# The start of a two-layer decoder step: x's first two tiles loaded first, and the first group of units walked pair by pair over them

**Trace summary.** The page is one execution under the profiler, slowest core; times in us unless marked ns, Lnnn a source line. Parts: engine busy times, 40 slices in busy tenths (PEclk is TensorE's granted clock), DMA queues, the critical chain, the costliest instruction groups (busy, mean ns, idle before and its releaser), DMA issues.

```text
span 2867.1 us, 41046 instructions; the slowest of 8 cores (2863.1 to 2867.1 us)
## 1 busy us (share of the span) xinstructions
PE 2619.6 (91%) x14608; PEld 1246.9 (43%) x14608; DVE 1387.5 (48%) x2439; ACT 817.8 (29%) x1392; POOL 331.6 (12%) x498
## 2 busy tenths in 40 slices
PE   2999999874998999999999999998659989999997
PEld 1444444331444444444444444443225444444443
DVE  1442345777567353433353243466755654443426
ACT  2401013664444211011231101255545431101013
POOL 0000000233223000000000000022332310000000
PEclk8999999986999999999999999999779989999999
DMA  9130230022101631321212132000220134132203
GB/s 183 44 67 16 44 54 1 1 45 35 21 1 34 112 60 55 79 56 34 45 23 45 23 51 47 17 1 1 51 44 1 31 63 90 45 73 52 45 1 123
DMA packets 36598, 129.76 MB, mean 45 GB/s; under 512 B 8496, under 2 KB 8880, under 8 KB 28720
## 3 DMA queue, kind: packets, MB, share of 16 engines
q0 software_dynamic: 16640, 90.86, 18.6%
q1 hardware_dynamic: 19760, 36.27, 4.0%
HBM read 199.99 MB, written 17.98 MB: 76 GB/s over the span
## 4 chain that ended last, share of the span: by engine, by line
PE 81%; DVE 7%; ACT 4%; issue 4%; DMA 2%; POOL 1%; DVEq 0%; ACTq 0%; SPq 0%; POOLq 0%
PE ps L556 19%; PE ps L561 19%; PE ps L582 19%; PE ps L930 4%; PE ps L720 4%; PE ps L602 3%; PE ps L607 3%; PE ps L748 3%; PE ps L625 2%; DMA x<-xT 2%; PE ps L498 2%; DVE xn L1350 1%; DVE l_xc L1784 1%; DVE l_xc L1813 1%; PE ps L886 1%
## 5 line engine op out<-in xcount | busy, mean ns | idle before, releaser
L556 PE MATMUL ps<-xn,r 128*128 128x512 bf16 (+1 forms) x3040 | 614.7, 346 | 9.6 <-DVE xn L1350 7.1
L1373 DVE TENSOR_TENSOR f_h<-f_sg,ps 128x512 bf16<-128x512 f32 (+1 forms) x380 | 226.9, 598 | 810.6 <-PE ps L561 727.1
L561 PE MATMUL ps<-xn,r 128*128 128x512 bf16 (+1 forms) x3040 | 609.5, 344 | 0.0
L1016 ACT ACTIVATE f_sg<-ps 128x512 f32<-128x512 f32 (+1 forms) x380 | 199.1, 525 | 1260.9 <-PE ps L556 1140.0
L582 PE MATMUL ps<-f_h,f_r 128*128 128x512 bf16 (+1 forms) x3040 | 551.0, 344 | 1.1 <-DVE x L1392 0.9
L1392 DVE SCALAR_TENSOR_TENSOR x<-ps,x 128x512 f32<-128x512 f32 (+1 forms) x560 | 328.5, 600 | 211.9 <-PE ps L582 201.2
L556 PEld LDWEIGHTS ps<-xn,r 128*128 128x128 bf16 x3040 | 263.0, 99 | 300.2 <-issue 24.4
L561 PEld LDWEIGHTS ps<-xn,r 128*128 128x128 bf16 x3040 | 265.0, 98 | 288.0 <-issue 1.9
L582 PEld LDWEIGHTS ps<-f_h,f_r 128*128 128x128 bf16 x3040 | 261.0, 98 | 288.7 <-issue 1.7
L1350 DVE SCALAR_TENSOR_TENSOR xn<-x,vec,rs 128x512 bf16<-128x512 f32 (+1 forms) x240 | 157.2, 712 | 37.5 <-ACT rs L988 37.5
L720 PE MATMUL ps<-xn,r 128*128 128x512 bf16 (+1 forms) x640 | 139.7, 376 | 38.6 <-ACT t_h L1277 9.8
(11 more groups left out here) (203 smaller groups left out, 2357.1 us busy)
## 6 DMA issues: line engine op xcount, KB each, us to landing
r<-wgu POOLq DMA_DIRECT2D x44, 1024.0 KB, 15.7
f_r<-wdn POOLq DMA_DIRECT2D x44, 512.0 KB, 9.3
x<-xT SPq DMA_DIRECT2D x4, 2048.0 KB, 17.7
r<-win POOLq DMA_DIRECT2D x8, 1024.0 KB, 13.6
s_F<-sCT SPq DMA_DIRECT2D x16, 512.0 KB, 8.7
oCT<-s_F SPq DMA_DIRECT2D x16, 512.0 KB, 2.7
yT<-x SPq DMA_DIRECT2D x4, 2048.0 KB, 8.3
r<-wlr POOLq DMA_DIRECT2D x4, 1024.0 KB, 12.7
```

Source lines behind the costliest of these rows:

```text
L556: i = pe.e.matmul(pg[:, 0:n], lhsT=wt[:, kc, jj * 128:(jj + 1) * 128], rhs=xn[:, kc, c0:c0 + n], start=(kc == 0), stop=(kc == NKC - 1))
L561: i = pe.e.matmul(pu[:, 0:n], lhsT=wt[:, kc, 256 + jj * 128:256 + (jj + 1) * 128], rhs=xn[:, kc, c0:c0 + n], start=(kc == 0), stop=(kc == ...
L1016: act.e.activation(out=sg[u % 2][:, 0:n], in_=ps[(b0 + 2 * u) % 7][:, 0:n], func=AF.Silu).then_inc(act.done, act.tick("sg", l, f, g, u))
L1373: dve.e.tensor_tensor(out=hg[:, jl, c0:c0 + n], in0=sg[u % 2][:, 0:n], in1=ps[(b0 + 2 * u + 1) % 7][:, 0:n], op=ALU.mult).then_inc(dve.don ...
```

**Timings so far.**

| what | value |
|---|---|
| median of three runs | 2869.64 us (2868.97 to 2870.53) |
| profiled execution | 2868.19 us |
| its span, slowest core | 2867.1 us (8 cores: 2863.1 to 2867.1) |
| PE busy | 2619.6 us, 91% |
| DVE busy | 1387.5 us, 48% |
| ACT busy | 817.8 us, 29% |
| Silu (L1016) | mean 525 ns |
| gate product (L1373) | mean 598 ns |
| queue q0, weights: MB, share of 16 engines' span | 90.86, 18.6% |
| queue q1, x and the rest: MB, share of 16 engines' span | 36.27, 4.0% |
| chain that ended last, share by PE | 81% |

**Reference program.**

```python
def rmsnorm(x, g):
    xf = x.astype(jnp.float32)
    y = xf * lax.rsqrt(jnp.mean(xf * xf, axis=-1, keepdims=True) + EPS) * g.astype(jnp.float32)
    return y.astype(x.dtype)

def swiglu(x, w_gate, w_up, w_down):
    return (jax.nn.silu(x @ w_gate) * (x @ w_up)) @ w_down

def trunk(x, W, states):
    for l in range(DEPTH):
        x = x + 0.5 * swiglu(rmsnorm(x, W['g_ff1'][l]), W['w_ff1_gate'][l], W['w_ff1_up'][l], W['w_ff1_down'][l])
        ...
        mix, new_st = mixer(rmsnorm(x, W['g_mix'][l]), W, l, st)
        x = x + mix
        x = x + 0.5 * swiglu(rmsnorm(x, W['g_ff2'][l]), W['w_ff2_gate'][l], W['w_ff2_up'][l], W['w_ff2_down'][l])
        ...
    y = rmsnorm(x, W['g_final'])
    ...
```

**Patch.** SyncE asks for x's first tile and, without a wait, for the second in two halves; the third is asked for when the third weight piece has landed. GpSimd asks for the first three weight pieces when the first half of x's second tile has landed, and for all further weights when the third tile has landed. The norms of the first two tiles are made ahead of all units. The first group's first twelve units go pair by pair over tiles 0 and 1. The norm of tile 2 is placed at units 10 and 11: its square ahead of the Silu of unit 10, its norm sum behind unit 10, its root behind the Silu of unit 11, its eight multiplications behind the product of unit 11.

```diff
+    def units(l, f, g):
+
+        nj = 2 * len(GROUPS[f][g])
+        if (l, f, g) == (0, 0, 0):
+            return ([(t, j + i) for j in range(0, nj, 2) for t in (0, 1) for i in (0, 1)]
+                    + [(t, j) for t in range(2, NTL) for j in range(nj)])
+        return [(t, j) for t in range(NTL) for j in range(nj)]
+
+    def last_unit(l, f, g, t):
+
+        return max(u for u, (t_, j) in enumerate(units(l, f, g)) if t_ == t)
+
     def pe_ffn(l, f):
         if (l, f) == (0, 0):
             pe_norm((l, f), 0)
+            pe_norm((l, f), 1)
         if f == 1:
             heads_over(pe, l)
...
+            for u, (ti, jl) in enumerate(units(l, f, g)):
+                c0, n = TILES[ti]
+                jp, jj = pairs[jl // 2], jl % 2
+                wt = R8[w_gu(l, f, jp) % NR8]
+                pg, pu = ps[(b0 + 2 * u) % 7], ps[(b0 + 2 * u + 1) % 7]
+                if ti == 0:
+                    pe.wait_ge(*r8_has(w_gu(l, f, jp)))
+                if g == 0 and jl == 0:
+                    pe.wait_ge(dve.done, dve.at("xn", (l, f), ti))
...
+                if g == 0 and (l, f) == (0, 0) and ti + 1 < NTL and (ti > 1 and jl == 1 or u == 10):
+                    pe_norm((l, f), ti + 1)
...
             act.wait_ge(d_x[ti].done, 16)
+            if ti == 1:
+                act.wait_ge(d_x1b.done, 16)
...
-            act_square((l, f), 0)
-            act_root((l, f), 0)
+            for ti in (0, 1):
+                act_square((l, f), ti)
+                act_root((l, f), ti)
...
+                if g == 0 and (l, f) == (0, 0) and ti + 1 < NTL and (ti > 1 and jl == 0 or u == 10):
+                    act_square((l, f), ti + 1)
+                act.wait_ge(pe.done, pe.at("gate", l, f, g, u))
...
+                if g == 0 and (l, f) == (0, 0) and ti + 1 < NTL and (ti > 1 and jl == 2 or u == 11):
+                    act_root((l, f), ti + 1)
...
-            for kc in range(NKC):
-                dve_norm((l, f), 0, kc)
+            for ti in (0, 1):
+                for kc in range(NKC):
+                    dve_norm((l, f), ti, kc)
...
+                if u == 11 and (l, f, g) == (0, 0, 0):
+                    for kc in range(NKC):
+                        dve_norm((l, f), 2, kc)
+                if g == 0 and (l, f) == (0, 0) and 1 < ti < NTL - 1 and jl in (2, 3, 4):
+                    for kc in range(3 * (jl - 2), min(3 * (jl - 1), NKC)):
+                        dve_norm((l, f), ti + 1, kc)
...
+            if (l, f, g) == (0, 0, 0):
+                pool_items(NR8 - 1)
+                pool.e.dma_start(out=wrg[:], in_=wrg_d[0]).then_inc(d_wrg.done, d_wrg.tick())
+                pool.e.dma_start(out=wg[:], in_=wgt_d[0]).then_inc(d_wg.done, d_wg.tick())
             pool_items(w_gu(l, f, pairs[-1]) + NR8)
 
     def pool_program():
-        pool_items(0)
-        pool.wait_ge(d_x[0].done, 16)
-        pool_items(NR8 - 1)
-        pool.e.dma_start(out=wrg[:], in_=wrg_d[0]).then_inc(d_wrg.done, d_wrg.tick())
-        pool.e.dma_start(out=wg[:], in_=wgt_d[0]).then_inc(d_wg.done, d_wg.tick())
+        pool.wait_ge(d_x[1].done, 16)
+        pool_items(2)
+        pool.wait_ge(d_x[2].done, 16)
...
-            if ti >= 1:
+            if ti == 1:
+                sp.e.dma_start(out=x[:, 0:4, c0:c0 + n], in_=xT_d[:, 0:4, c0:c0 + n]).then_inc(d_x[ti].done, d_x[ti].tick())
+                sp.e.dma_start(out=x[:, 4:8, c0:c0 + n], in_=xT_d[:, 4:8, c0:c0 + n]).then_inc(d_x1b.done, d_x1b.tick())
+                continue
+            if ti == 2:
+                sp.wait_ge(*r8_has(2))
+            elif ti > 2:
                 sp.wait_ge(d_x[ti - 1].done, 16)
             sp.e.dma_start(out=x[:, :, c0:c0 + n], in_=xT_d[:, :, c0:c0 + n]).then_inc(d_x[ti].done, d_x[ti].tick())
```

More of the change, by code:

```diff
@@ L153, in _emit @@
     d_x = [slot(f"d_x{t}") for t in range(NTL)]
+    d_x1b = slot("d_x1b")
     d_y = [slot(f"d_y{t}") for t in range(NTL)]
@@ new lines, in pe_ffn @@
+            for u, (ti, jl) in enumerate(units(l, f, g)):
[7 more added lines that the diff above has]
+                    pe.wait_ge(dve.done, dve.at("xn", (l, f), ti))
+                pe.wait_ge(*ffn_freed(l, f, b0 + 2 * u))
+                for kc in range(NKC):
+                    i = pe.e.matmul(pg[:, 0:n], lhsT=wt[:, kc, jj * 128:(jj + 1) * 128],
+                                    rhs=xn[:, kc, c0:c0 + n], start=(kc == 0), stop=(kc == NKC - 1))
+                i.then_inc(pe.done, pe.tick("gate", l, f, g, u))
+                pe.wait_ge(*ffn_freed(l, f, b0 + 2 * u + 1))
+                for kc in range(NKC):
+                    i = pe.e.matmul(pu[:, 0:n], lhsT=wt[:, kc, 256 + jj * 128:256 + (jj + 1) * 128],
+                                    rhs=xn[:, kc, c0:c0 + n], start=(kc == 0), stop=(kc == NKC - 1))
+                i.then_inc(pe.done, pe.tick("up", l, f, g, u))
+                if ti == NTL - 1 and jj == 1:
+                    pe.note("used8", w_gu(l, f, jp))
+                if state_half(f, g, ti, jl) is not None:
+                    pe_state(l, state_half(f, g, ti, jl))
+                if g == 0 and (l, f) == (0, 0) and ti + 1 < NTL and (ti > 1 and jl == 1 or u == 10):
+                    pe_norm((l, f), ti + 1)
+                if g == 0 and (l, f) != (0, 0) and ti == 0 and jl < 2:
+                    pe_norm((l, f), 3 + jl)
@@ L574, in pe_ffn @@
             for ti, (c0, n) in enumerate(TILES):
-                pe.wait_ge(dve.done, dve.at("hg", l, f, g, ti * nj + nj - 1))
+                pe.wait_ge(dve.done, dve.at("hg", l, f, g, last_unit(l, f, g, ti)))
                 for m in range(NKC):
@@ L1001, in act_ffn @@
             b0 = ffn_base(l, f, g)
[L1002 to L1019, removed]
+            for u, (ti, jl) in enumerate(units(l, f, g)):
+                n = TILES[ti][1]
+                if g == 0 and (l, f) == (0, 0) and ti + 1 < NTL and (ti > 1 and jl == 0 or u == 10):
+                    act_square((l, f), ti + 1)
+                act.wait_ge(pe.done, pe.at("gate", l, f, g, u))
+                if u >= 2:
+                    act.wait_ge(dve.done, dve.at("hg", l, f, g, u - 2))
+                elif g > 0:
+                    act.wait_ge(dve.done, dve.at("hg", l, f, g - 1, 2 * len(GROUPS[f][g - 1]) * NTL - 2 + u))
+                elif f == 1:
+                    act.wait_ge(dve.done, dve.at("ht", l, NTL - 1, NTU - 2 + u))
+                elif l > 0:
+                    act.wait_ge(dve.done, dve.at("hg", l - 1, 1, LASTG, 2 * len(GROUPS[1][LASTG]) * NTL - 2 + u))
+                act.e.activation(out=sg[u % 2][:, 0:n], in_=ps[(b0 + 2 * u) % 7][:, 0:n], func=AF.Silu).then_inc(
+                    act.done, act.tick("sg", l, f, g, u))
+                if g == 0 and (l, f) == (0, 0) and ti + 1 < NTL and (ti > 1 and jl == 2 or u == 11):
+                    act_root((l, f), ti + 1)
         if f == 1:
@@ L1361, in dve_ffn @@
             b0 = ffn_base(l, f, g)
[L1362 to L1385, removed]
@@ new lines, in dve_ffn @@
+            for u, (ti, jl) in enumerate(units(l, f, g)):
+                c0, n = TILES[ti]
+                if f == 1 and g == 0 and u == 0:
+                    heads_over(dve, l)
+                dve.wait_ge(act.done, act.at("sg", l, f, g, u))
+                dve.wait_ge(pe.done, pe.at("up", l, f, g, u))
+                if g > 0:
+                    dve.wait_ge(pe.done, pe.at("down", l, f, g - 1, ti * NKC + NKC - 1))
+                elif f == 0 and l > 0:
+                    dve.wait_ge(pe.done, pe.at("down", l - 1, 1, LASTG, ti * NKC + NKC - 1))
+                dve.e.tensor_tensor(out=hg[:, jl, c0:c0 + n], in0=sg[u % 2][:, 0:n],
+                                    in1=ps[(b0 + 2 * u + 1) % 7][:, 0:n], op=ALU.mult).then_inc(
+                    dve.done, dve.tick("hg", l, f, g, u))
+                if f == 1 and g == 1 and u == 0:
+                    dve_state_v(l, 0)
+                if state_half(f, g, ti, jl) is not None:
+                    dve_state(l, state_half(f, g, ti, jl))
+                if u == 11 and (l, f, g) == (0, 0, 0):
+                    for kc in range(NKC):
+                        dve_norm((l, f), 2, kc)
+                if g == 0 and (l, f) == (0, 0) and 1 < ti < NTL - 1 and jl in (2, 3, 4):
+                    for kc in range(3 * (jl - 2), min(3 * (jl - 1), NKC)):
+                        dve_norm((l, f), ti + 1, kc)
+                if g == 0 and f == 1 and ti < 2:
+                    for kc in range(2 * jl, 2 * jl + 2):
+                        dve_norm((l, f), 3 + ti, kc)
```

**Effect.** The edit saved 0.62% of the run time.

| what | before | with the change |
|---|---|---|
| median of the runs | 2869.64 us | 2852.87 us |
| ratio to before, 95% interval | | 0.9938 [0.9924, 0.9952] |
| span of the slowest core, profiled execution | 2867.1 us | 2850.5 us |
| PE busy | 2619.6 us | 2621.4 us |
| the eight cores' spans | 2863.1 to 2867.1 | 2847.2 to 2850.5 |

The kernel is 16.8 us faster by the medians of the table.

The account below looks back on a forecast made before the run. The prediction took TensorE's waits for data at the start as the bound: tile 2 would begin near 79.3 us instead of 103.0, a gain of 23.7 us, giving 2846 us, range 2841 to 2853.

Parts of the forecast that it names:

- The main cause: Kernel start: TensorE waits because x's first two tiles share transfers with weight pieces; waits of 23.79, 7.15 and 20.08 us.
- the four pieces that the prediction named: Kernel start, before the change: four more weight pieces share transfers with x's second tile, for which TensorE idles 20.08 us.
- pieces two and three: First units: the second and third weight pieces land near 29 and 35 us, ahead of their use.
- the landing of x's first tile: Kernel start: 2.1 MB of x, alone from about 4 us, land near 10.8 us.
- Both norm sums: Before the first unit: norm sums of x's first two tiles, 3.25 and 3.3 us, the second ending at 26.1.
- The new wait ahead of tile 2: After unit 11: tile 2's root follows its Silu, all eight xn pieces follow the root; TensorE idles 7 us.
- restart: After the idle time ahead of tile 2: some 1.5 us more at the low clock.
- The forecast gain: Whole kernel: tile 2 begins near 79.3 us against 103.0 before, a gain of 23.7 us.
- tile 2's forecast start: First group: units from 26.1 end at 70.7, then 7 idle and 1.5 at low clock; near 79.3 us.
- TensorE never waits behind 62.63 us: Rest of the kernel: from 62.63 us on TensorE never starves, so what is saved before should reach the end.
- The way to not faster: Start: late weight pieces make each pair wait about 8 us, about 2870 us; within 0.2% 0.03, slower 0.01.

**Why the prediction was right in its direction and cause, and 6 to 7 us too high in the gain.**

**The main cause held.** The prediction said that TensorE waited at the start because x's first two tiles shared the transfers with weight pieces, and that asking for x first removes this. Putting the new order of transfers alone into the kernel before gave 2846.6 to 2850.3 us against 2869.6, all of the gain; putting in the new order of units and norms alone gave 2885.8 to 2887.6 us, a loss of 17. With both, the measured time is 2852.9, at the upper end of the forecast range of 2841 to 2853. TensorE's idle time at the start fell from 51.0 to 31.8 us, mostly because the square of x's second tile starts at 24.2 and not at 58.9. That tile had not been held up by being asked for late. Asked for only behind the first tile, as before, but ahead of the weights, it took 11 us where it had taken 38.8, and the kernel took the same time (2852.1 to 2852.8 us). What had held it up were the weights beside it: the four pieces that the prediction named, and three down pieces that it did not.

The Trainium skill says the same of such sharing in "DMA: Bandwidth & Descriptors", section "Issuing engines are not separate DMA queues": transfers asked for by different engines run on the same 16 DMA engines and interleave. The trace agrees: with the first weight piece beside it x's first tile landed at 20.0 us, without it, on the eight cores, at 14.5 to 16.3.

**The walk over two tiles was not needed.** The prediction had pieces two and three ahead of their use, and said nothing of what the walk adds. It adds nothing: with the first twelve units tile by tile again, and all else as in the change, the kernel took 2850.2 to 2851.0 us and no core waited for a weight piece. Tile by tile, a piece serves two units, which take 6.9 us, and the pieces come about that far apart.

**The step that failed is the landing of x's first tile.** The prediction put it at 10.8 us: 2.1 MB from 4 us on, which is 309 GB/s from the first byte, near the 324 to 410 GB/s that x reached alone in the kernel before. It landed at 15.4 on the slowest core, 4.6 us later. Both norm sums took 3.57 us and not 3.25 and 3.3, another 0.6. So the units began at 31.3 and not at 26.1. With x's second tile held back until the first had landed, the first still took until 12.8 to 13.9 us: alone on its core, it moved only some 140 to 220 GB/s up to about 8 us. Of the 4.0 us between 10.8 and the cores' median of 14.8, 2.7 are there with the tile alone, most of them this slow start, and 1.3 are the second tile moving along. The slices of the kernel before showed about 150 GB/s in the same stretch, and the prediction put all of it down to the weights.

**The new wait ahead of tile 2 was forecast rightly, its restart too low.** Predicted: about 7 us idle and 1.5 at the low clock, because tile 2's root stands behind the Silu of unit 11 and its eight multiplications behind that. Measured: 7.38 us, and two units that took 9.2 us where they take 6.9 at full clock. The first gate product of them took 3.57 us for eight matmuls, 1.89 at full clock. The granted clock was 0.50 from 82.8 to 86.2 us, the lower of its two levels (1.2 of 2.4 GHz), and 1.00 from 88.6 on; in the kernel before it was 0.50 as well from 62.6 to 66.0, behind the 20.08 us of idle time. So the restart cost 2.3, not 1.5.

**The sum.** The forecast gain was 23.7 us. Less 5.2 for the later start of the units, plus 0.5 for twelve units and a norm sum that ended 44.1 us after their start and not 44.6, less 0.4 for the longer wait and 0.8 for the restart: 17.8; it is 17.9 if tile 2's forecast start is taken as 79.2, to which its terms add up, and not as 79.3. That is what tile 3's norm sum shows (109.93 to 92.03). 17.6 of it reaches the last down product, and 16.6 the span of that core.

**That TensorE never waits behind 62.63 us is true of the first 400 us only.** The prediction counted on it for the saving to reach the end. TensorE waits later in both kernels, 43.1 us for GpSimd in ten waits alone. But these waits stayed as they were, or changed into one another: 6.4 us for weights and 6.1 for a normalised tile became 9.6 and 2.9. So the saving reached the end all the same.

**The way to not faster did not occur.** It had each pair wait about 8 us for late weight pieces. They did land later than predicted: the first near 30.6 and not 23, the third at 44 and not 35. Part of it is that the first was asked for at 19.8 and not at 13.5; and it took 10.8 us, where the prediction had 6 to 7 and a start, for which it showed no row. But the units began later too, and each piece was there in time. The first was so by some 0.7 us, and not by the 3 us of the prediction, so it was partly luck: with x's second tile held back until the first had landed, four of the eight cores waited 0.3 to 1.0 us for it.

**What stood behind the wait.** Placing tile 2's norm three units earlier cut the 7.38 us to 0.30, but gave only some 5 us (2846.7 to 2848.5 against 2851.6 to 2852.9): TensorE then waited for tile 3's square, 4.5 us on the slowest core and 8.3 on another. With the change, x's fourth tile is asked for when the third has landed, together with three down pieces and two more gate and up pieces, and took 30 us on the slowest core. Asking for it with the third tile, ahead of those weights, brought 2840.9 us, some 11 below the change.

**What to carry to other kernels.**

At the start of a kernel, ask first for what the first chain of norms needs and count each further transfer in flight as a delay of it; here the order of the computation then did not matter, as a weight piece arrived about as fast as its units ran. When a wait is removed, look for the transfer that it had hidden, and look on every core, since the slowest one sets the time. Take the rate of a transfer from the same stretch of the kernel, its first microseconds too.

**What the runs showed of the hardware that was not expected.**

- A transfer of x (2 MB, rows of 2 KB) that is alone on its core starts slowly. At the start of the kernel it moved about 140 to 220 GB/s from 5.6 to 8 us and over 300 from 9 us on. The third tile, asked for at 43.98 us with nothing beside it on its core, showed the same. These are the slices of 1.175 us from 43 us on, in the kernel after:

```profile
...
GB/s 14 0 0 152 150 253 260 389 396 194 0 0 37 138 176 267 295 237 213 187 150 159 188 213 209 200 202 227 209 167 186 180 204 167 164 193 195 187 195 212
...
```

Its bytes start to move about 2.5 us after the asking, at 152 GB/s, reach 389 some 5 us later, and what waited for the tile goes on at 55.7, 11.7 us after the asking. The stores of y at the end of the kernel before, of the same size, moved 387 GB/s in their first full slice of 0.55 us. What holds the first microseconds of a load back was not tried; that all eight cores load at about the same time is a candidate.

The Trainium skill, in "SBUF — State Buffer", section "The DMA setup-cost knee", gives a transfer's time as about 2 us and its bytes over 436 GB/s; for 2.1 MB that would be, as an estimate from that page, 6.8 us. The trace differs, and the measurement decides: the first tile alone took 11.5 us from its issue until ScalarE's square began (median of the cores, 10.8 to 11.9), and the third 11.7.

- A transfer that is asked for behind another on the same queue moves beside it and takes time from it: with x's second tile asked for right behind the first, the first landed 1.3 us later (median of the cores) than alone.

The Trainium skill, in "DMA: Bandwidth & Descriptors", section "Two DMAs through the same engine are not ordered", says that nothing orders transfers across the 16 engines. Here the two overlapped, but the first still landed first (15.4 us, and 19.2 for the first half of the second), so no run shows them out of order.

- Behind weights, the same transfer lands at very different times on the eight cores: the square of x's fourth tile could start anywhere between 75.0 and 86.7 us with tile 2's norm placed earlier, while the first tile's landings lie within 2 us of each other. Asked for ahead of the weights, all fourth tiles were there by the time ScalarE was free, at 72.8 to 74.3.
